# A decoder layer on eight cores: work spread over the retention chunks, the last blocks cut in two, and the state's decay moved from GpSimd to VectorE and ScalarE

### Which function is being tuned?

```python
h = x * (1.0 + scale_m) + shift_m               # shift, scale, gate: projections of silu(c)
z = h @ w_in                                    # (2048, 3584): cg xin bg | q k v g
y_conv = bg * conv3(cg * xin)                   # short causal convolution, 512 channels
q, k = rotary(q), rotary(k) * 128 ** -0.5       # 4 heads of 128, chunks of 128 rows
# per chunk and head: scores = (q k^T) * decay_mask
#   r = scores v + (q * xi) @ state
#   state = kv + chunk_decay[head] * state      # kv = (k * zeta)^T v
y_ret = silu(g) * groupnorm_per_head(r)
x = layernorm(alpha * x + gate_m * (concat(y_conv, y_ret) @ w_out))
h = x * (1.0 + scale_f) + shift_f
x = layernorm(alpha * x + gate_f * ((silu(h @ w_gate) * (h @ w_up)) @ w_down))
```

### What does the change do?

Three things. The fillers of chunks 7 to 11 and of the last steps stand in other places, with x1 norms and output tile 11 moved accordingly. The last seven gate/up blocks are done in two halves of 256 columns (rows of the sequence), with down tiles 12 and 13 between the second halves; the centring of the final norm comes one tile earlier. The state's decay is a scalar operand of VectorE's sum and of ScalarE's copy, head by head, and GpSimd's product is removed; `U32` now holds the state before the decay.

```diff
-    F[8] = [x(3, 0, 2), x(3, 2, 4), x(3, 4, 6) + ada(7), x(3, 6, 8)]
-    for n, i in ((9, 12), (11, 15)):
-        c = conv(i)
-        F[n] = [[c[0]], [], [c[1]], [c[2]]]
-    c, d = conv(13), conv(14)
-    F[10] = [[c[0]], [c[1]], [c[2], d[0]], [d[1], d[2]]]
+    F[7][3] += x(3, 0, 2)
+    F[8] = [x(3, 2, 4), x(3, 4, 6), x(3, 6, 8) + ada(7), [("c1", 12)]]
+    F[9] = [[("c2", 12)], [("c1", 13)], [("c3", 12)], [("c2", 13)]]
+    F[10] = [[("c1", 14)], [("c3", 13)], [("c2", 14)], [("c1", 15)]]
+    F[11] = [[("c3", 14)], [], [("c2", 15)], [("c3", 15)]]
...
-    F[15] = [h2(0, 0, 2), h2(0, 2, 3), [a[0]] + h2(0, 3, 4) + [a[1]], h2(0, 4, 5) + [b[0]] + h2(0, 5, 6) + [b[1]]]
-    a, b = out(8), out(9)
-    F[16] = [[a[0]], [a[1]] + h2(0, 6, 8), [b[0], b[1]] + h2(1, 0, 2), h2(1, 2, 4)]
-    F[17] = [h2(1, 4, 5), h2(1, 5, 8), out(10), []]
+    F[15] = [h2(0, 0, 2), h2(0, 2, 4), [a[0]], [a[1]] + h2(0, 4, 5) + [b[0]] + h2(0, 5, 6) + [b[1]]]
+    a, b, c, d = out(8), out(9), out(10), out(11)
+    F[16] = [[a[0]], h2(0, 6, 7) + [a[1]] + h2(0, 7, 8), [b[0]], [b[1]] + h2(1, 0, 1)]
+    F[17] = [h2(1, 1, 2) + [c[0]] + h2(1, 2, 3), [c[1]] + h2(1, 3, 5), h2(1, 5, 6) + [d[0]] + h2(1, 6, 8) + [d[1]], []]
...
-    for fi in range(7):
-        P.append(("gu", k, len(loads) - 7 + fi, 2, fi, 3))
-        k += 1
-        if fi % 2 == 0:
-            P.append(("dn", 2, 8 + fi // 2))
-    P.extend(("dn", 2, n) for n in range(12, 16))
+    for part in (1, 2):
+        for fi in range(7):
+            P.append(("gu", k, len(loads) - 7 + fi, 2, fi, 3, part))
+            k += 1
+            if part == 1 and fi % 2 == 0:
+                P.append(("dn", 2, 8 + fi // 2))
+            if part == 2 and fi in (2, 5):
+                P.append(("dn", 2, 12 + fi // 3))
+    P.extend(("dn", 2, n) for n in range(14, 16))
...
+PART = {0: slice(0, 512), 1: slice(0, 256), 2: slice(256, 512)}
...
 # ScalarE, chunk n
-                e.wait_ge(s["pl_u32"], n)
+                e.wait_ge(s["dve_u32a"], n)
                 e.wait_ge(s["pe_r"], n)
-                e.activation(out=U16, in_=U32, func=AF.Copy).then_inc(s["act_u16"], 1)
+                for h in range(4):
+                    e.activation(out=U16[:, h, :], in_=U32[:, h, :], func=AF.Copy, scale=gL4[:, h:h + 1]).then_inc(s["act_u16"], 1)
...
 # VectorE, chunk n
-                e.tensor_tensor(out=U32, in0=ps[6].rearrange("p (h i) -> p h i", h=4), in1=U32, op=ALU.add).then_inc(s["dve_u32a"], 1)
+                for h in range(4):
+                    ins = e.scalar_tensor_tensor(out=U32[:, h, :], in0=U32[:, h, :], scalar=gL4[:, h:h + 1], in1=ps[6][:, h * 128:(h + 1) * 128],
+                                                 op0=ALU.mult, op1=ALU.add)
+                ins.then_inc(s["dve_u32a"], 1)
...
 # VectorE, last group
                     if p[1] == 2:
-                        if 1 <= n < NT - 1:
-                            center_x2(n - 1)
...
                         stats(R[n], l2[n % 2], s["dve_bn2"], s["dve_mv2"], n)
-            finish_x2(NT - 2)
-            finish_x2(NT - 1)
+                        if n < NT - 1:
+                            center_x2(n)
+            center_half(NT - 1, 0)
+            center_half(NT - 1, 1)
+            for n in (NT - 2, NT - 1):
+                for half in range(2):
+                    finish_half(n, half)
...
 # GpSimd, chunk n
-                e.wait_ge(s["dve_u32a"], n)
-                e.tensor_tensor(out=U32, in0=U32, in1=gL4.unsqueeze(2).to_broadcast([128, 4, 128]), op=ALU.mult).then_inc(s["pl_u32"], 1)
...
 # GpSimd, last group
-                    if 2 <= n:
-                        affine_x2(n - 2)
                     rstd_row(n, l2[n % 2], s["dve_mv2"], s["pl_ve2"], s["pl_rstd2"], s["act_x2"])
+                    if 1 <= n < NT - 1:
+                        affine_x2(n - 1)
```

More of the change, by code:

```diff
@@ L104, in gu @@
         nonlocal k
-        P.append(("gu", k, len(loads) - 1 if li is None else li, gi, fi, b))
+        P.append(("gu", k, len(loads) - 1 if li is None else li, gi, fi, b, 0))
         k += 1
@@ L114, in ffn_order @@
         P.append(("aff", fi))
-        P.append(("out", 11 + fi))
-    extra = {3: [("out", 14), ("h2", 2, 0)], 4: [("out", 15), ("h2", 2, 1)], 5: [("h2", 2, 2), ("h2", 2, 3), ("norm", 15)],
+        P.append(("out", 12 + fi))
+    extra = {3: [("out", 15), ("h2", 2, 0)], 4: [("h2", 2, 1), ("h2", 2, 2)], 5: [("h2", 2, 3), ("norm", 15)],
              6: [("h2", 3, 0), ("h2", 3, 1)], 7: [("h2", 3, 2), ("h2", 3, 3)]}
@@ L301, in build @@
         "dve_res dve_bn1 dve_mv1 dve_nmr1 dve_lng dve_lnb dve_a dve_dn dve_bn2 dve_mv2 dve_lng2 dve_last "
-        "pl_c pl_ve pl_rstd pl_nmr pl_qk pl_yret pl_u32 pl_wout pl_ve1 pl_rstd1 pl_wd pl_ve2 pl_rstd2 pl_lnb2"
+        "pl_c pl_ve pl_rstd pl_nmr pl_qk pl_yret pl_wout pl_ve1 pl_rstd1 pl_wd pl_ve2 pl_rstd2 pl_lnb2"
     ).split()
@@ L328, in build @@
         load_first = [min(k for k in range(len(GU)) if GU[k][0] == i) for i in range(len(LOADS))]
-        a_done = {(gi, b): max(k for k in range(len(GU)) if GU[k][1] == gi and GU[k][3] == b) + 1 for gi in range(3) for b in range(4)}
+        a_done = {(gi, b, t): max(k for k in range(len(GU)) if GU[k][1] == gi and GU[k][3] == b and PART[GU[k][4]].start <= 128 * t) + 1
+                  for gi in range(3) for b in range(4) for t in range(4)}
         def wslot(li):
@@ L525, in retention @@
                 if n > 0:
-                    e.wait_ge(s["act_u16"], n)
+                    e.wait_ge(s["act_u16"], 4 * n)
                 for h in range(4):
@@ L586, in gate_up @@
             def gate_up(k):
-                li, gi, fi, b = GU[k]
-                w, pb = wslot(li), 2 * (k % 2)
+                li, gi, fi, b, part = GU[k]
+                w, pb, cs = wslot(li), 2 * (k % 2), PART[part]
+                ncol = cs.stop - cs.start
                 e.wait_ge(d_wgu[w], wcount(li))
@@ L597, in gate_up @@
                     for kc in range(8):
-                        ins = e.matmul(ps[pb + gu], lhsT=wgu[w][:, gu, kc, :], rhs=h2T[b][:, kc, :], start=(kc == 0), stop=(kc == 7))
+                        ins = e.matmul(ps[pb + gu][:, 0:ncol], lhsT=wgu[w][:, gu, kc, :], rhs=h2T[b][:, kc, cs],
+                                       start=(kc == 0), stop=(kc == 7))
                     ins.then_inc(s["pe_gu"], 1)
@@ L619, in down @@
                 ng = FF_GROUPS[gi][1] - FF_GROUPS[gi][0]
-                e.wait_ge(s["dve_a"], a_done[gi, tb])
+                e.wait_ge(s["dve_a"], a_done[gi, tb, t])
                 e.wait_ge(s["pl_wd"], FF_GROUPS[gi][1])
@@ L635, in _ @@
             retention(NT - 1)
-            gate_up(0)
             for it in FILL[16][2]:
                 fill(it)
-            gate_up(1)
+            gate_up(0)
             for it in FILL[16][3]:
                 fill(it)
-            transpose_y(NT - 1)
+            gate_up(1)
             for it in FILL[17][0]:
                 fill(it)
+            transpose_y(NT - 1)
+            for it in FILL[17][1]:
+                fill(it)
             gate_up(2)
-            for it in FILL[17][1] + FILL[17][2]:
+            for it in FILL[17][2]:
                 fill(it)
@@ L744, in _ @@
                 qk_evac(n - 1)
+                if n >= 13:
+                    x1_norm(2 * n - 26)
                 if n == 1:
@@ L769, in _ @@
                     fill(it)
-                if 12 <= n < 15:
-                    x1_norm(2 * n - 24)
             def silu(k):
@@ L776, in silu @@
                     e.wait_ge(s["dve_a"], k - 3)
-                e.activation(out=sgate[k % 4], in_=ps[2 * (k % 2)], func=AF.Silu).then_inc(s["act_si"], 1)
+                cs = PART[GU[k][4]]
+                ncol = cs.stop - cs.start
+                e.activation(out=sgate[k % 4][:, 0:ncol], in_=ps[2 * (k % 2)][:, 0:ncol], func=AF.Silu).then_inc(s["act_si"], 1)
             qk_evac(NT - 1)
+            fill(FILL[16][1][0])
             x1_norm(6)
-            for it in FILL[16][0] + FILL[16][1]:
-                fill(it)
+            fill(FILL[16][1][2])
             y_evac(NT - 2)
             x1_norm(7)
+            norm_heads(NT - 1)
             silu(0)
-            norm_heads(NT - 1)
-            for it in FILL[16][2]:
+            for it in FILL[16][3]:
                 fill(it)
@@ L790, in _ @@
             silu(1)
-            for it in FILL[16][3]:
-                fill(it)
-            y_evac(NT - 1)
             for it in FILL[17][0]:
@@ L796, in _ @@
             x1_norm(9)
+            y_evac(NT - 1)
+            for it in FILL[17][1]:
+                fill(it)
             silu(2)
-            for it in FILL[17][1] + FILL[17][2]:
+            x1_norm(10)
+            for it in FILL[17][2]:
                 fill(it)
@@ L815, in _ @@
                     h2_evac(8 * p[1] + 2 * p[2] + 1, pair(p) + 1)
-                elif p[0] == "dn" and p[1] == 2 and 1 <= p[2] < NT - 1:
-                    x2_norm(p[2] - 1)
+                elif p[0] == "dn" and p[1] == 2 and p[2] < NT - 2:
```

(58 more changed lines are left out.)

### What did one profiled run look like?

One profiled execution on the slowest core, in us unless ns is written; L12 is line 12 of the kernel. 1 busy time (PEld: TensorE's weight loads), 2 busy tenths in 40 slices (PEclk: granted clock), 3 DMA queues, 4 the chain that ended last, 5 costly groups with the idle time before them and its releaser, 6 DMA issues.

```text
span 868.5 us, 12638 instructions; the slowest of 8 cores (864.0 to 868.5 us)
## 1 busy us (share of the span) xinstructions
PE 781.8 (90%) x4168; PEld 385.4 (44%) x4248; DVE 452.1 (52%) x740; ACT 220.2 (25%) x384; POOL 313.9 (36%) x333
## 2 busy tenths in 40 slices
PE   0388999999989998899999999999999999999982
PEld 0334445445445444544554444444444444444440
DVE  0046455766466773557558854321124422279778
ACT  1021354435522453622541100011110011112221
POOL 4002235763734573222336610123320036455434
PEclk9689999999999999999999999999999999999995
DMA  8999998762202390248869940146362039782213
GB/s 172 177 155 210 206 187 165 127 97 51 68 25 74 97 146 26 74 75 120 121 75 149 153 62 1 30 92 97 54 94 24 1 62 151 80 101 95 97 49 121
DMA packets 108958, 85.96 MB, mean 99 GB/s; under 512 B 79712, under 2 KB 95328, under 8 KB 108896
## 3 DMA queue, kind: packets, MB, share of 16 engines
q0 software_dynamic: 94640, 39.33, 40.9%
q1 hardware_dynamic: 14256, 45.83, 15.8%
HBM read 116.08 MB, written 8.39 MB: 143 GB/s over the span
## 4 chain that ended last, share of the span: by engine, by line
PE 78%; DVE 8%; issue 5%; DMA 5%; POOL 2%; ACT 1%; DVEq 0%; another core or an unknown queue 0%; POOLq 0%; ACTq 0%
PE ps L598 34%; PE ps L624 16%; PE ps L358 8%; PE ps L367 6%; DMA arena<-w_in 5%; PE ps L437 5%; PE ps L375 3%; PE ps L444 1%; PE ps L352 1%; DVE arena L972 1%; DVE arena L857 1%; DVE arena L900 1%; PE ps L461 1%; DVE arena L889 1%; DVE arena L888 1%
## 5 line engine op out<-in xcount | busy, mean ns | idle before, releaser
L598 PE MATMUL ps<-arena 128*128 128x512 bf16 x1378 | 305.9, 379 | 2.1 <-ACT arena L704 0.5
L598 PEld LDWEIGHTS ps<-arena 128*128 128x128 bf16 x1408 | 137.7, 98 | 164.8 <-issue 0.5
L624 PE MATMUL ps<-arena 128*128 128x512 bf16 x691 | 155.2, 382 | 2.8 <-DVE arena L1055 2.1
L1017 DVE TENSOR_TENSOR arena<-ps,arena 128x512 bf16<-128x512 f32 x88 | 60.5, 690 | 170.2 <-PE ps L598 158.1
L777 ACT ACTIVATE arena<-ps 128x512 f32<-128x512 f32 x88 | 51.9, 594 | 289.0 <-PE ps L598 289.0
L624 PEld LDWEIGHTS ps<-arena 128*128 128x128 bf16 x704 | 69.2, 98 | 86.7 <-issue 4.8
L358 PE MATMUL ps<-arena 128*128 128x512 bf16 x372 | 88.5, 386 | 14.0 <-DMA arena<-w_in 4.0
L1218 POOL TENSOR_TENSOR arena<-arena 128x1024 bf16<-128x1024 f32 x22 | 52.0, 2365 | 99.3 <-PE ps L624 99.2
L367 PE MATMUL ps<-arena 128*128 128x512 bf16 x370 | 86.7, 383 | 0.8
L1152 POOL DMA_DIRECT2D arena<-w_gate x37 | 34.6, 934 | 131.0 <-PE ps L598 130.8
L437 PE MATMUL ps<-arena 128*128 128x512 bf16 x248 | 59.7, 387 | 5.1 <-DVE arena L915 2.9
(11 more groups left out here) (89 smaller groups left out, 783.2 us busy)
## 6 DMA issues: line engine op xcount, KB each, us to landing
arena<-x SPq DMA_DIRECT2D x32, 512.0 KB, 6.9
arena<-w_down SPq DMA_DIRECT2D x22, 512.0 KB, 4.6
arena<-w_gate POOLq DMA_DIRECT2D x37, 256.0 KB, 4.7
arena<-w_up POOLq DMA_DIRECT2D x37, 256.0 KB, 6.2
arena<-ada_w POOLq DMA_DIRECT2D x8, 1024.0 KB, 13.8
arena<-w_in POOLq DMA_DIRECT2D x7, 1024.0 KB, 65.7
out<-arena SPq DMA_DIRECT2D x14, 512.0 KB, 2.6
arena<-ada_w POOLq DMA_DIRECT2D x2, 2048.0 KB, 31.7
```

The costliest lines, as they stand in the source:

```text
L598: ins = e.matmul(ps[pb + gu], lhsT=wgu[w][:, gu, kc, :], rhs=h2T[b][:, kc, :], start=(kc == 0), stop=(kc == 7))
L624: ins = e.matmul(ps[pb + half], lhsT=aT[:, tb, fi, t * 128:(t + 1) * 128], rhs=wd_s[:, fi, half * 512:(half + 1) * 512], start=(fi == 0), ...
L1017: e.tensor_tensor(out=aT[:, b, fi, :], in0=ps[2 * (k % 2) + 1], in1=sgate[k % 4], op=ALU.mult).then_inc(s["dve_a"], 1)
```

### How fast was the old version?

| what | value |
|---|---|
| median of 3 runs | 869.75 us (868.0 to 872.42) |
| profiled execution, its own time | 870.04 us |
| span in its profile (slowest core) | 868.5 us |
| spans of the eight cores | 864.0 to 868.5 us |
| TensorE matmul busy | 781.8 us, 90% of the span |
| VectorE, GpSimd, ScalarE busy | 452.1, 313.9, 220.2 us |
| chain of work that ended last | TensorE 78%, VectorE 8%, issue 5%, DMA 5%, GpSimd 2%, ScalarE 1% |

### What was predicted before the run?

The prediction took TensorE to be busy almost without a gap in the middle and VectorE to bound the end. From 869.75 us it took off 8 at the end and 3 in the chunks: 858.75, given as 859 us, range 852 to 866.

### Faster or slower?

Run time went up by 1.4%.

| | before | after |
|---|---|---|
| median | 869.54 us (4 runs) | 882.15 us (4 runs) |
| ratio | | 1.0141, 95% interval 1.0112 to 1.0169 |
| profiled execution, its own time | 870.04 us | 882.79 us |
| span in its profile | 868.5 us | 881.2 us |
| busy TensorE, VectorE | 781.8, 452.1 us | 791.3, 445.2 us |

A forecast was written before the change was run, and what follows sets the result against it.

The forecast's parts named there:

- 8 us gained at the end: Last 100 us: halved gate/up blocks with down tiles 12 and 13 among them give VectorE earlier work; counted 8 us.
- VectorE's idle time of 8.8 us will be filled: From 820 to 840 us VectorE idles 8.8 us; sums and statistics of down tiles 12 and 13 would fill it.
- the 0.7 us for seven products cut in two: Last gate/up blocks: VectorE's seven products, each done as two halves, cost back some 0.7 us, an estimate.
- The gain in the chunks: Retention chunks: evenly spread convolution groups and the reordered chunk end cover part of TensorE's gaps; 3 us, little more than a guess.
- The decay counted nothing: State decay in the chunks: GpSimd's product and the copy lie off TensorE's path, so replacing them was counted as nothing.
- The way to the slower side: Chunks: four sums delay VectorE's mask-to-statistics chain about 0.5 us each, end stays VectorE-bound; about 874 us, slower by over 0.5%: 0.04.

### Why was the prediction wrong?

Forecast were 859 us, from 869.75, with 8 us gained at the end and 3 in the chunks. Measured were 882.15 us against 869.54: 12.6 us slower (ratio 1.0141, interval 1.0112 to 1.0169).

**The main cause is the place of one instruction in ScalarE's program.** The change let the final norm of a tile run right behind its own down tile instead of one tile later. On VectorE and GpSimd that is a gain; on ScalarE it puts the norm in front of the SiLU of the next gate/up block, and the norm must wait for its tile's sums, statistics, centring and power. SiLU's matmuls were done, but SiLU stood behind; VectorE's product of a block's gate and up parts waited for SiLU (26.0 us in all, against 3.0 in the kernel before), and TensorE for the products (18.2 us, before none). With that one line put back, and everything else as changed, the kernel took 859.88 us instead of 882.15: 22.3 us. In the two traces TensorE then waits 15.6 us less for VectorE (5.1 instead of 20.7, sums included) and works 7.5 us less on the same 4360 matmuls (783.8 instead of 791.3), which together are about the 23.0 us by which the span is shorter. The Trainium skill, page "PSUM — Partial Sum Buffer", section "Engine vs sequencer instructions", says that the queues of ScalarE, VectorE and GpSimd are strictly first in, first out; the trace agrees, two ready SiLU ran as a pair (0.64 us) right behind a norm before which ScalarE had stood idle for 5.52 us.

**Halving the blocks tripled the price.** With whole blocks the same order cost 7.0 us (864.85 against 857.87). The chain from a tile's sums over the norm and SiLU to the next tile's sums takes 7.2 us; a half block is 1.8 us of TensorE's time, so that two of them and a down tile, 6.5 us, don't cover it. That shortfall is small (0.54 us a tile). More was lost among the second halves, where three half blocks lie between two down tiles: the program lets TensorE run only two blocks ahead of their products, 3.65 us of work, and it then stood 3.56 and 3.20 us at the third block and 5.06 us before the last two down tiles, 11.8 of the 18.2 us. Two whole blocks are about 7 us of work.

**"VectorE's idle time of 8.8 us will be filled" is the step of the prediction that failed.** It did not go through ScalarE's program, where the earlier norm stands, but added up VectorE's busy and idle time, took for granted that work would be ready whenever VectorE was free, and so put the waits between the engines at nothing. From 830 to 840 us VectorE then worked 3.79 us instead of 5.87: it waited 2.0 us for SiLU and most of the rest for TensorE, which had itself stood 3.56 us for the product behind that SiLU. Counted as 8 us gained, the new end cost 18.5 us (882.15 against 863.61 with the end wholly as before). Nor was halving itself worth the 8 us once the order was mended: halved 859.88, whole 857.87, so no gain (2.0 us longer, with overlapping intervals); with the norm one tile later on all engines 864.98 against 863.61, no gain either. An estimate says why: with ScalarE's norm late, the last four tiles in the whole blocks take VectorE 4.4 us each against TensorE's 3.0, so bringing two of them forward could give back some 2.8 us (2 times 1.4); TensorE's waits for products in the half blocks are 5.1 us. Two smaller points of that step: in the kernel before five down tiles, 11 to 15, follow the last block, not four; and the 0.7 us for seven products cut in two came from no row, where in the traces two half products took 0.76 us as a pair against 0.69 for a whole one.

**What the prediction passed over was a gain at the same place.** VectorE's centring took 2.3 to 4.1 us where it met GpSimd's addition, and 1.3 us once it stood ahead of it; in the last tiles VectorE then took 4.4 us a tile instead of 6.0. With whole blocks, this earlier centring on VectorE and GpSimd, and ScalarE's norm late, the kernel took 857.87 us; with the end wholly as before 863.61, so it is worth about 5.7 us (two sets of runs, their kernels before 0.35 us apart), together with the new finish of the last two tiles, which was not tried by itself. The Trainium skill, page "SBUF — State Buffer", section "Who interferes with whom", says that a VectorE instruction with two SBUF inputs contends with a GpSimd instruction that reads SBUF, for a pair of ports that the two engines share, and that the order of issue decides which of them blocks. The trace agrees for the centring, whose inputs both lie in SBUF: begun 0.64 us into an addition of 2.35 us it took 2.78 us.

**The gain in the chunks was under-sized.** Counted were 3 us; with the new fillers and the new decay alone, and the end as before, the kernel took 863.61 us against 870.44, 6.8 us. The first down tile of the last group started 6.2 us earlier in the trace of the changed kernel (3.3 to 8.5 us earlier in those of the six kernels with parts put back), and TensorE's waits between 75 and 380 us add up to 18 us instead of 23. Which of the moved fillers brought it was not tried.

**The decay counted nothing, and that was right.** Put back alone it gave 881.24 us against 882.15, within the intervals. GpSimd's product had stood off TensorE's path, and so do the four copies, though ScalarE is busy about 10 us longer with them; for the four sums TensorE waited 1.3 us in all, three times. The way to the slower side that the prediction named, a longer mask-to-statistics chain in the chunks, did not come about: the chunks gained time, and the loss lies at the end.

Step by step through the measured kernels: from 870.44 us new fillers and decay -6.8, earlier centring -5.7, halved blocks +2.0, ScalarE's norm in front of SiLU +22.3, to 882.15. Each step is the difference of two measured kernels, so the sum is bound to come out and proves nothing by itself; in another order the shares differ, for halving costs 17.3 us where ScalarE's norm is already early (864.85 to 882.15).

### What carries over to other kernels?

Before work is moved earlier on one engine, go through the program of every engine that takes part, and ask of each moved instruction what stands behind it and how long it will wait: busy and idle sums don't show this. An instruction that has to wait for a long chain belongs behind the work that others wait for. When blocks are cut smaller, compare the engine's work between two hand-overs with the chain of that hand-over (here 6.5 against 7.2 us), and count how far the buffers let it run ahead while the chain is under way (here two half blocks, 3.65 us).

### What did the runs show of the hardware?

Two things had not been expected. GpSimd's power for one column took 0.55 us where nothing of VectorE's centring ran beside it (the kernel with the whole norm put back), and 1.34 us when it was issued while the centring ran (the changed kernel), ending 0.4 us after it; the centring itself kept its 1.3 us there, so the cost moved to the smaller instruction. Sums of VectorE that read PSUM were not slowed by GpSimd's large addition: two of them took 1.27 us beside it (the kernel with ScalarE's norm alone put back), against 1.28 us with GpSimd idle (the changed kernel).

TensorE pays twice for such waits. In the kernel with whole blocks and ScalarE's norm at its own tile, TensorE stood idle for 3.75 us up to 806.0 us; from 806 to 809 us the granted clock was 0.50, the lower level of 1.2 GHz where 1.00 is 2.4 GHz, then 0.61 up to 812.3 us and 1.00 behind that; the 16 matmuls behind the wait took 6.34 instead of 3.62 us. In the changed kernel the clock was 0.54 from 835.5 to 838.8 us, right behind a wait of 3.56 us, and the 16 short matmuls there took 3.36 instead of 1.91 us.
